# Retention output in a hybrid decoder step: gate, group norm and swish multiplied in another order and on other engines

**Trace summary.** One profiled execution on the slowest core, in us unless ns is written; L12 is line 12 of the kernel. 1 busy time (PEld: TensorE's weight loads), 2 busy tenths in 40 slices (PEclk: granted clock), 3 DMA queues, 4 the chain that ended last, 5 costly groups with the idle time before them and its releaser, 6 DMA issues.

```text
span 1671.8 us, 28748 instructions; the slowest of 8 cores (1645.2 to 1671.8 us)
## 1 busy us (share of the span) xinstructions
PE 1472.6 (88%) x9526; PEld 756.4 (45%) x9526; DVE 810.7 (48%) x1466; ACT 584.2 (35%) x958; POOL 587.7 (35%) x590
## 2 busy tenths in 40 slices
PE   2898878988996768999979898879889998999998
PEld 1455334444553333444434465444445554444443
DVE  2455475545552343444445355757363425344345
ACT  4222165552431144433444221465634213312112
POOL 2664337563242210011023575457462432000001
PEclk9898989999998979999999999989999999999999
DMA  9564742735696859999996774344608335644332
GB/s 230 94 147 82 130 96 39 151 52 116 143 232 130 181 149 194 174 163 164 167 203 147 164 130 83 62 87 62 100 12 161 53 52 128 112 76 67 60 52 107
DMA packets 168630, 198.59 MB, mean 119 GB/s; under 512 B 7662, under 2 KB 152302, under 8 KB 168314
## 3 DMA queue, kind: packets, MB, share of 16 engines
q0 software_dynamic: 92544, 106.31, 43.4%
q1 hardware_dynamic: 75946, 90.45, 17.9%
HBM read 265.68 MB, written 39.31 MB: 182 GB/s over the span
## 4 chain that ended last, share of the span: by engine, by line
PE 70%; DMA 12%; DVE 6%; issue 5%; ACT 4%; POOL 3%; SPq 0%; DVEq 0%; POOLq 0%; ACTq 0%
PE ps L463 58%; DMA S32s<-sret 4%; DMA wbuf<-w_in 4%; PE ps L740 3%; DMA xin<-xp 2%; DVE td L1705 1%; DMA zc<-scr_z 1%; PE ps L561 1%; DVE td L1747 1%; PE ps L939 1%; PE ps L573 1%; PE ps L974 1%; ACT zp L1264 1%; PE ps L874 1%; ACT v_bf L1272 1%
## 5 line engine op out<-in xcount | busy, mean ns | idle before, releaser
L463 PE MATMUL ps<-actT,wbuf 128*128 128x512 bf16 x2304 | 529.6, 388 | 18.3 <-DMA wbuf<-w_in 10.6
L463 PE MATMUL ps<-wbuf,actT 128*128 128x512 bf16 x1536 | 359.9, 385 | 8.1 <-DVE td L1747 4.2
L463 PEld LDWEIGHTS ps<-actT,wbuf 128*128 128x128 bf16 x2304 | 225.5, 100 | 296.1 <-issue 49.7
L463 PE MATMUL ps<-wbuf,rT 128*128 128x512 bf16 x1024 | 230.4, 382 | 0.1
L463 PEld LDWEIGHTS ps<-wbuf,actT 128*128 128x128 bf16 x1536 | 149.1, 99 | 179.1 <-issue 23.2
L1947 DVE SCALAR_TENSOR_TENSOR rT<-ps,ta 128x512 bf16<-128x512 f32 x128 | 88.5, 691 | 162.5 <-ACT ta L1423 162.3
L2074 POOL TENSOR_TENSOR Ab<-wtab,chant 128x1152 bf16<-128x1152 bf16 x64 | 133.8, 2122 | 52.5 <-PE ps L740 41.6
L463 PEld LDWEIGHTS ps<-wbuf,rT 128*128 128x128 bf16 x1024 | 98.5, 99 | 118.2 <-issue 7.5
L1423 ACT ACTIVATE ta<-ps 128x512 f32<-128x512 f32 x128 | 76.4, 597 | 208.7 <-PE ps L463 207.8
L1967 DVE TENSOR_TENSOR merged<-ps,merged 128x512 f32<-128x512 f32 x128 | 88.0, 690 | 114.4 <-PE ps L463 112.8
L1705 DVE TENSOR_TENSOR td<-ps,cs 128x512 f32<-128x512 f32 x128 | 79.7, 682 | 25.1 <-PE ps L463 19.7
(11 more groups left out here) (236 smaller groups left out, 1913.0 us busy)
## 6 DMA issues: line engine op xcount, KB each, us to landing
wbuf<-w_in POOLq DMA_DIRECT2D x40, 1024.0 KB, 14.9
S32s<-sret SPq DMA_DIRECT2D x32, 512.0 KB, 8.8
srs<-S32s SPq DMA_DIRECT2D x32, 512.0 KB, 7.6
wbuf<-w_up POOLq DMA_DIRECT2D x16, 1024.0 KB, 14.0
wbuf<-w_dn POOLq DMA_DIRECT2D x16, 1024.0 KB, 10.4
xin<-xp SPq DMA_DIRECT2D x24, 512.0 KB, 8.4
Kb<-ck POOLq DMA_DIRECT2D x16, 512.0 KB, 11.3
Vb<-cv POOLq DMA_DIRECT2D x16, 512.0 KB, 12.9
```

The costliest lines, as they stand in the source:

```text
L463: ins = pe.matmul(out, lhsT(kc), rhs(kc), start=kc == 0, stop=kc == 7)
```

**Timings so far.**

| what | before |
|---|---|
| time, median of 3 runs | 1678.91 us (1671.9 to 1750.87) |
| the profiled execution: its own time / its span | 1673.32 us / 1671.8 us (cores 1645.2 to 1671.8) |
| busy, share of the span | PE 88%, DVE 48%, ACT 35%, POOL 35% |
| chain that ended last | PE 70%, DMA 12%, DVE 6%, issue 5%, ACT 4%, POOL 3% |
| retention stretch 244 to 293 us: busy | PE 40.85, DVE 28.51, ACT 27.57, POOL 36.37 of 49 us |
| starts of L2154 in two successive turns | 261.15 and 267.37 us |

**Reference program.**

```python
def _standardize(x):
    xf = x.astype(jnp.float32)
    mu = jnp.mean(xf, axis=-1, keepdims=True)
    xc = xf - mu
    return xc * lax.rsqrt(jnp.mean(xc * xc, axis=-1, keepdims=True) + EPS)

o, s_new = _retention(qr, kr, vr, s_ret, _log_gammas())
o = _standardize(o).reshape(B, L, D_RET) * ret_gn_g
ret_out = (o * jax.nn.silu(g)).astype(x.dtype)
...
gates = jax.nn.sigmoid(gate_logits).reshape(B, L, N_BRANCH, D_MODEL)
merged = gates[:, :, 0] * ret_out + gates[:, :, 1] * conv_out + gates[:, :, 2] * xa_out
```

**Change tried.** Before, GpSimd formed silu(g) times the norm weight in `merged`, multiplied it by the normed `o`, and then by the gate. Now it forms silu(g) times the norm weight in the row buffer. VectorE computes (o - mean) times that, without the root. ScalarE makes the gate as root/2 * tanh + root/2, in two halves, since each head has its own root; for that GpSimd computes 4 (var + eps) to the power -1/2 with two small instructions and the power. One product on GpSimd, of the two results, writes `merged`. The counters that free the row buffers follow.

```diff
@@ ScalarE
-                    t, s, v = row("ta", key, p_out, *key)
+                    t, s, v = row("ta", key, d_out, *P, "gn", j, c, 1)
...
                     act.activation(t, PS[BANK[key]], AF.Tanh, scale=0.5).then_inc(a_out.s, a_out.hit(*key))
                     act.wait_ge(a_out.s, a_out.at(*key))
-                    act.activation(t, t, AF.Copy, scale=0.5, bias=0.5).then_inc(a_out.s, a_out.hit(*key, "gate"))
+                    act.wait_ge(p_norm.s, p_norm.at(*P, "gn", j, c))
+                    for hh in range(2):
+                        half_root = sml[:, 16 + 2 * (c % 2) + hh:17 + 2 * (c % 2) + hh]
+                        th = t[:, hh * HD:(hh + 1) * HD]
+                        ins = act.activation(th, th, AF.Identity, scale=half_root, bias=half_root)
+                    ins.then_inc(a_out.s, a_out.hit(*key, "gate"))
@@ VectorE
-                r, s, v = row("td", key, p_out, *key)
+                r, s, v = row("td", key, p_out, *P, "s0", j, c)
                 if v:
                     dve.wait_ge(s, v)
-                dve.wait_ge(p_norm.s, p_norm.at(*key))
+                dve.wait_ge(p_out.s, p_out.at(*P, "g", j, c))
+                gain = tar(P + ("g", j, c))
                 for hh in range(2):
-                    dve.tensor_scalar(r[:, hh * HD:(hh + 1) * HD], o[:, hh * HD:(hh + 1) * HD], mvt[:, q + hh, 0:1],
-                                      sml[:, 16 + q + hh:17 + q + hh], ALU.subtract, ALU.mult).then_inc(
+                    dve.wait_ge(d_norm.s, d_norm.at(*P, "gnag", j, c, hh))
+                    dve.scalar_tensor_tensor(r[:, hh * HD:(hh + 1) * HD], o[:, hh * HD:(hh + 1) * HD], mvt[:, q + hh, 0:1],
+                                             gain[:, hh * HD:(hh + 1) * HD], ALU.subtract, ALU.mult).then_inc(
                         d_out.s, d_out.hit(*key, hh))
@@ GpSimd
-                    if j == 0:
-                        pool.wait_ge(zst[c].s, zst[c].at(u, c))
-                    pool.tensor_tensor(mg, tar(key), rowbt[:, H(j)], ALU.mult).then_inc(p_out.s, p_out.hit(*key))
+                    pool.tensor_tensor(tar(key), tar(key), rowbt[:, H(j)], ALU.mult).then_inc(p_out.s, p_out.hit(*key))
...
                     pool.wait_ge(d_norm.s, d_norm.at(*P, "gnag", j, c, 1))
+                    if c >= 2:
+                        pool.wait_ge(a_out.s, a_out.at(*P, "s0", j, c - 2, "gate"))
+                    for hh in range(2):
+                        ins = pool.tensor_scalar(sml[:, 16 + q + hh:17 + q + hh], mvt[:, q + hh, 1:2], 4.0,
+                                                 col(C_EPSQ + 2 * j + hh), ALU.mult, ALU.add)
+                    ins.then_inc(p_norm.s, p_norm.hit(*key, "var"))
                     r = sml[:, 16 + q:18 + q]
-                    pool.tensor_tensor(r, mvt[:, q:q + 2, 1], col(C_EPSQ + 2 * j, 2), ALU.add).then_inc(
-                        p_norm.s, p_norm.hit(*key, "var"))
...
                     pool.wait_ge(d_out.s, d_out.at(*key, 1))
-                    pool.wait_ge(p_out.s, p_out.at(*P, "g", j, c))
-                    pool.tensor_tensor(mg, mg, tdr(key), ALU.mult).then_inc(p_out.s, p_out.hit(*key))
                     key = P + ("s0", j, c)
                     pool.wait_ge(a_out.s, a_out.at(*key, "gate"))
-                    pool.wait_ge(p_out.s, p_out.at(*P, "gn", j, c))
-                    pool.tensor_tensor(mg, mg, tar(key), ALU.mult).then_inc(p_out.s, p_out.hit(*key))
+                    if j == 0:
+                        pool.wait_ge(zst[c].s, zst[c].at(u, c))
+                    pool.tensor_tensor(mg, tdr(P + ("gn", j, c)), tar(key), ALU.mult).then_inc(p_out.s, p_out.hit(*key))
@@ constants
-        cvec[:, C_EPSQ + h] = EPS * np.exp(-2 * lg[h] * (p + 1))
+        cvec[:, C_EPSQ + h] = 4 * EPS * np.exp(-2 * lg[h] * (p + 1))
```

**Estimate beforehand.** A GpSimd-VectorE loop of 6.22 us a turn was taken to bound the retention chunks; 25 turns times 0.95 is 24 us, less 3 gives 21 net, so from near 1676 to 1655 us, range 1646 to 1667.

**Effect.** The kernel now needs 1.6% less time.

The changed kernel is faster. Its ratio to the kernel before is 0.9841, with a 95% interval of 0.9807 to 0.9875, from times of 1648.06 and 1649.19 us against 1671.9, 1674.9 and 1678.91 before. (In its two other runs the cores of one die had a lower granted clock, 0.89 and 0.85, so the plain median of all four, 1697.69 us, isn't compared.) One more execution, outside the ratio, took 1648.57 us. The profiled spans of the eight cores went from 1645.2 to 1671.8 us down to 1630.8 to 1646.5 us.

A forecast was written before the change was run, and what follows sets the result against it.

The forecast's parts named there:

- Bound and loop: In the 32 chunks of the retention stretches, a loop between GpSimd and VectorE bounds the kernel, 6.22 us a turn.
- The bank comes free earlier: In retention chunks one product (1.27 us) leaves GpSimd and VectorE awaits the gain product, not the root, freeing PSUM earlier.
- The new loop's size: In a retention turn, gain product, variances, root, gate, closing product and handovers make 5.15 us, just what TensorE needs.
- TensorE's own turn: In a retention turn TensorE has only 5.16 us of work and waits 1.06 us for the PSUM bank.
- The count: About 25 retention chunks show the wait, 0.95 us each, 24 us; less 3 for late gates, 21 us net.
- Absorption: Behind the retention loops nothing absorbs the 21 us gain; later state and column transfers follow the same loops' progress.
- The way to the other side: ScalarE's gate, waiting for the root, delays casts TensorE needs by 1.5 us a turn: turn 6.7 us, kernel ends at 1690.

**Why the prediction was right, and where its terms were off.**

The forecast was 1655 us, a gain of 21 us, from a shorter turn in the 32 chunks of the retention stretches. The time moved that way and by about that much: times of 1648 and 1649 us, a ratio of 0.9841 (0.9807 to 0.9875), which is 27 us of 1675.

**The main cause.** Before, each chunk was paced by a closed loop of GpSimd and VectorE (three products, root, normed output, and round again) of 6.22 us, while TensorE needed 4.99 us for its own work and then waited for the PSUM bank that VectorE frees. The change replaced it by another loop of 5.44 us (closing product, gain product, variances, power, gate), and 28 intervals of 0.78 us are 21.8 of the 22.2 us by which the retention stretches got shorter. TensorE's waits for VectorE's normed output fell from 27.4 to 6.7 us.

**Bound and loop.** The forecast said that a loop between the engines, and not one engine's load, sets the turn. That was right. With the third product put back on GpSimd, so that it does more work than in the kernel before, the turn stayed at 5.42 us and the ratio at 0.9829. With the closing product issued one chunk later and no work removed, the turn fell from the changed kernel's 5.44 to 4.98 us.

**"The bank comes free earlier".** The forecast named two effects together: one product less on GpSimd, and VectorE waiting for the gain product in place of the root. Neither is needed where the other is there. With the product folded into VectorE but the wait for the root kept (and the root itself left out of the result), the ratio was 0.979, at 4.99 us a turn. With all three products kept but VectorE freed from the root, the turn was 5.42 us. Either half of the change breaks the old loop; together they give 5.44, because moving the root into ScalarE's gate puts that gate behind GpSimd's power, and GpSimd's closing product behind the gate. GpSimd was idle 1.39 us a turn for it. So, by 5.42 against 5.44 us, the removed product of 1.27 us bought nothing on top of the moved root: it uncovered a wait of its own size.

**The new loop's size, a step that was off.** The new loop of GpSimd and ScalarE was foreseen, as 5.15 us, "just what TensorE needs", for a turn of 5.2 to 5.3. It measured 5.44. Its terms: the two small variance instructions take 0.61 and not 0.45 us; the gate takes 1.09 and not 0.95. The forecast took the gate from ScalarE's value eviction (476 ns at 256 wide), which reads PSUM and has one column operand (a value for each partition), while the gate reads SBUF, has two, and takes 593 ns. Two column operands cost 183 ns in these traces: at 512 wide the gate of the kernel before, a copy with constants, takes 630 ns, and the gate in one piece 813. That is 92 ns for each, most of the 117 ns between 476 and 593; the rest is open. The Trainium skill, page "ScalarE: Activation LUTs", section "What ACT_TABLE_LOAD costs", states 186 ns + 0.833 ns an element with constants, about 93 ns more for each column operand and an overlap of about 93 ns between two in a row. An estimate by it is 585 ns for one half, 1077 ns for both and 799 ns for the gate in one piece. The trace agrees within 2%: 593, 1090 and 813 ns. With the gate in one piece (one 512 wide instruction for both heads) the turn fell by the 0.28 us that the gate lost, from 5.44 to 5.16, which shows that this term lies in the loop with its full length.

**TensorE's own turn, also off.** It was put at 5.16 us and is 4.99, as the two kernels show in which TensorE doesn't wait in its steady part (product folded with the root still waited for; closing product one chunk later). The 5.16 came from adding up a chain where the state matmuls follow a wait and count 0.60 us; where they follow no wait they count 0.44. The trace before has such a turn, too: early in the first stretch the chain has TensorE's column matmuls (L463) from 244.47 and again from 249.47, with no wait between, 5.00 us. So the changed kernel has 0.45 us a turn still to win, where the forecast saw none.

**The count.** The forecast took 25 turns with a visible wait, 0.95 us each, less 3 for a late gate, a figure that no row gave: 21 us. The right sum is 28 intervals of 0.78: 21.8. The smaller step and the larger number cancel, which is luck. Counting waits undercounts: all 28 intervals of the kernel before are at least 6.20 us long, so each of them paid, and not 25. For the same reason the 27.4 us of TensorE's waits were not, as the forecast had it, the most that could be won directly: with the product folded and the root still waited for the stretches became 36.6 us shorter, and with the closing product one chunk later 35.5 us.

**Absorption.** That nothing behind the stage would swallow the gain was right for this change: 22.2 us in the stretches, about 27 us (1.59% of 1675) in the total, whose interval is 6 us to either side. In the two profiled executions the span of the median core fell by 18.9 us (1656.5 to 1637.6) and that of the slowest by 25.3, so what the total shows beyond the stretches may be no more than how far the slowest core stood from the others. Whether any of it is real stays open.

**The way to the other side.** It was that ScalarE's gate, waiting for the root, delays the state casts which TensorE needs. In the changed kernel no wait of TensorE for the state cast stands among its waits, and the kernel with the third product put back had 1.6 us of them in the whole span. ScalarE's cast of the turned keys did come late twice: TensorE waited 2.0 us for it in the changed kernel and not at all before. That is far from 1.5 us a turn. The gate did turn into the bound, but by way of GpSimd's closing product.

**What to carry to other kernels.**

Where engines hand each other one item after the other, find the loop that closes from one turn to the next and add up its links, handovers included: 4.94 us of work and 0.50 us of handover made the 5.44 here. Taking work out of a loop is worth nothing where another engine's result, asked for at the same place, only then comes into view; look for the wait that the removed work was covering. Where an instruction needs another engine's answer to a request just made (power, gate, closing product), try to issue it one item later: here this cost no work and took the turn from 5.44 to 4.98 us. And read an engine's own turn where it doesn't wait (4.99 us here), not by taking the wait off a turn that has one (5.16).

**What the runs showed of the hardware.**

VectorE's (o - mean) times a full tensor in SBUF took 476 ns at 128 x 256 from PSUM, less than the 540 ns of (o - mean) times a column operand, one value for each of the 128 partitions. With a column of ones in place of the root it took 535 ns. In this kernel a second column operand was thus dearer than a second full operand: 0.99 against 0.88 us for the pair of a chunk.

GpSimd's small instructions are far from free in a loop of 5 us: 267 ns for a multiply and add on 128 x 1, 692 ns for a power on 128 x 2, against 1.27 us for a product of 128 x 512.

ScalarE's change from a copy with constants to an identity with column operands brought no table load: ScalarE made 13 of them, of 1283 ns each, both before and after (core 0). By the Trainium skill, page "ScalarE: Activation LUTs", section "Table sets: the hidden batching unit", identity and copy are in every set. The trace agrees: 13 loads in either kernel.
